# Queries' sums of squares behind the second values' projection, and the keys' halo copies ahead of the solver, in a two-layer hybrid decoder trunk

## What was changed

QSUM moves on TensorE from behind the keys' second convolution to behind the second values' projection, which itself stands behind `l16_p`; KHT takes its place ahead of it in bank `tb`. On DVE the matching `qn` moves behind the evacuation of PJ3. On POOL the two `halo_in` of the keys' tiles move from the start of the odd step to the even step before, ahead of the solver.

```diff
@@ -74,7 +74,7 @@
         a = (("PJ0", keys), ("PJ1", keys), ("CV0", keys), ("Z", tok), ("CV1", keys), ("PJ2", pre2), ("PJ3", pre2),
              ("GR", keys), ("VG", tok), ("CV2", pre2), ("CV3", pre2), ("XT", turn), ("ZG", tok), ("GT", keys),
              ("OP0", main), ("OP1", main))
-        tb = (("KTR", pre2), ("QSUM", pre2), ("KHT", main), ("KSUM", keys), ("OGT", main), ("VTR", pre2))
+        tb = (("KTR", pre2), ("KHT", main), ("QSUM", pre2), ("KSUM", keys), ("OGT", main), ("VTR", pre2))
         i0 = (("QK", pre2), ("L16P", pre2), ("L16Y", pre2), ("L32P", pre2), ("L64P", pre2), ("W", pre2))
         i1 = (("QK", pre2), ("L16Y", pre2), ("L32Y", pre2), ("L64Y", pre2), ("W", pre2))
     ra = (("ZM", main), ("O2", main), ("GA", main))
@@ -587,6 +587,9 @@
                         norm_scale_D(c)
                     if main:
                         norm_scale_G(c)
+                    if stages(it + 1)[4]:
+                        halo_in("PJ0", it + 1)
+                        halo_in("PJ1", it + 1)
                     if pre1:
                         e.wait_ge(S["vq_in"], 16 * (b + 1))
                         stepped(e.tensor_copy(out=Wq[:, 1:240:34], in_=Vq[:, 1:240:34]))
@@ -602,8 +605,6 @@
                 else:
                     b, k = (it + 1) // 2, (it + 3) // 2
                     if keys:
-                        halo_in("PJ0", it)
-                        halo_in("PJ1", it)
                         halo_out("PJ0", it)
                     if pre2:
                         e.wait_ge(S["v_out"], 32 * (b + 1))
@@ -989,23 +990,22 @@
                         token_major("Z", it, Z_)
                     if keys:
                         conv(it, 1)
-                    if pre2:
+                    if main:
+                        ga(c)
+                    if pre2:
+                        pj(it, 2, b, V_, 0)
+                        e.wait_ge(S["xy_in"], 32 * (b + 1))
+                        e.wait_ge(S["vmask_ready"], b + 1)
+                        l16_p(it)
+                    if main:
+                        kv(c)
+                    if pre2:
+                        pj(it, 3, b, V_, 256)
                         bank_free("tb", "QSUM", it)
                         e.wait_ge(S["sqq_ready"], b + 1)
                         for j in range(8):
                             ins = mm(TB[:, j:j + 1], sqs[:, j % 4, (j // 4) * 128:(j // 4 + 1) * 128], ones_bf[:])
                         ins.then_inc(S["tb_filled"], 1)
-                    if main:
-                        ga(c)
-                    if pre2:
-                        pj(it, 2, b, V_, 0)
-                        e.wait_ge(S["xy_in"], 32 * (b + 1))
-                        e.wait_ge(S["vmask_ready"], b + 1)
-                        l16_p(it)
-                    if main:
-                        kv(c)
-                    if pre2:
-                        pj(it, 3, b, V_, 256)
                         l16_xy(it, 0)
                         l16_xy(it, 1)
                     if keys:
@@ -1446,16 +1446,16 @@
                         for cc_ in range(2):
                             e.wait_ge(*filled("i%d" % cc_, "QK", it))
                             tt(attn[:, cc_], h4(I[cc_][:, :]), ET[:, cc_], ALU.mult).then_inc(S["i%d_read" % cc_], 1)
+                    if 0 <= c - 1 < NU:
+                        norm(c - 1)
+                    if main:
+                        ag_of(c)
+                        R_of(c)
+                    if pre2:
+                        raw_evac("PJ3", it)
                         e.wait_ge(*filled("tb", "QSUM", it))
                         e.tensor_scalar(out=qn[:, b % 2, :], in0=TB[:, 0:8], scalar1=EPS, scalar2=128.0 * 128.0 * EPS,
                                         op0=ALU.add, op1=ALU.mult).then_inc(S["tb_read"], 1)
-                    if 0 <= c - 1 < NU:
-                        norm(c - 1)
-                    if main:
-                        ag_of(c)
-                        R_of(c)
-                    if pre2:
-                        raw_evac("PJ3", it)
                         for cc_ in range(2):
                             i = 1 - cc_
                             e.wait_ge(*filled("i%d" % i, "L16Y", it))
```

More of the change, by code:

```diff
@@ L1008, in pe_prog @@
                         pj(it, 3, b, V_, 256)
+                        bank_free("tb", "QSUM", it)
+                        e.wait_ge(S["sqq_ready"], b + 1)
+                        for j in range(8):
+                            ins = mm(TB[:, j:j + 1], sqs[:, j % 4, (j // 4) * 128:(j // 4 + 1) * 128], ones_bf[:])
+                        ins.then_inc(S["tb_filled"], 1)
                         l16_xy(it, 0)
@@ L1448, in dve_prog @@
                             tt(attn[:, cc_], h4(I[cc_][:, :]), ET[:, cc_], ALU.mult).then_inc(S["i%d_read" % cc_], 1)
-                        e.wait_ge(*filled("tb", "QSUM", it))
-                        e.tensor_scalar(out=qn[:, b % 2, :], in0=TB[:, 0:8], scalar1=EPS, scalar2=128.0 * 128.0 * EPS,
-                                        op0=ALU.add, op1=ALU.mult).then_inc(S["tb_read"], 1)
                     if 0 <= c - 1 < NU:
@@ L1458, in dve_prog @@
                         raw_evac("PJ3", it)
+                        e.wait_ge(*filled("tb", "QSUM", it))
+                        e.tensor_scalar(out=qn[:, b % 2, :], in0=TB[:, 0:8], scalar1=EPS, scalar2=128.0 * 128.0 * EPS,
+                                        op0=ALU.add, op1=ALU.mult).then_inc(S["tb_read"], 1)
                         for cc_ in range(2):
```

## The program it belongs to

```python
def hybrid_layer(x, ...):                       # called DEPTH = 2 times, x <- result
    proj = jnp.einsum("btd,de->bte", x, w_in)
    (dn_q, dn_k, dn_v, dn_z, dn_b, dn_a,
     g_q, g_k, g_v, g_z, g_r) = _split(proj, IN_SIZES)
    dn_qkv = jax.nn.silu(causal_short_conv(jnp.concatenate([dn_q, dn_k, dn_v], axis=-1), conv_w))
    cq, ck, cv = _split(dn_qkv, (DN_KEY_WIDTH, DN_KEY_WIDTH, DN_WIDTH))
    q = l2norm(cq.reshape(bsz, t, DN_HEADS, DN_DK)) * (DN_DK ** -0.5)
    k = l2norm(ck.reshape(bsz, t, DN_HEADS, DN_DK))
...
    o_dn = gated_delta_rule_chunked(q, k, v, g, beta)   # per chunk: lower = I + strict(k_beta k^T * decay),
                                                        # [u, w] = triangular_solve(lower, rhs), state update
    o_dn = head_rms_norm(o_dn, dn_norm_g) * silu(dn_z)
...
    o_gla = gla_chunked(gq, gk, gv, log_f)
    o_gla = head_rms_norm(o_gla, gla_norm_g) * silu(g_z)
    y = jnp.einsum("bte,ed->btd", concatenate([o_dn, o_gla]), w_out)
    return layer_norm(DEEPNORM_ALPHA * x + y, ln_g, ln_b)
```

## The kernel as it stood

| what | value |
|---|---|
| time, median of 3 runs | 1269.81 us (1267.34 to 1271.68) |
| the profiled execution's own time | 1260.33 us |
| its span, slowest core | 1258.5 us |
| busy: PE, DVE, ACT, POOL | 997.6, 594.0, 540.6, 530.9 us |
| mean granted clock of the eight cores | 0.925 to 0.934 |
| chain that ended last, by engine | PE 35%, DMA 19%, POOL 17%, ACT 12%, issue 11% |
| PE idle before `l16_p` of the pair at 318 us; granted clock 318 to 320 us | 5.37 us; 0.50 |
| PE idle before `l16_p` of the pair at 390 us; granted clock 390 to 392 us | 1.53 us; 1.00 |
| the eight products of QSUM, one pair (start 383.95 us) | 0.34 us |
| longest single wait of PE for POOL's `raw` (halo) | 24.8 us |

### Profiler output for the unedited kernel

One profiled execution on the slowest core, in us unless ns is written; L12 is line 12 of the kernel. 1 busy time (PEld: TensorE's weight loads), 2 busy tenths in 40 slices (PEclk: granted clock), 3 DMA queues, 4 the chain that ended last, 5 costly groups with the idle time before them and its releaser, 6 DMA issues.

```text
span 1258.5 us, 34498 instructions; the slowest of 8 cores (1244.0 to 1258.5 us)
## 1 busy us (share of the span) xinstructions
PE 997.6 (79%) x12240; PEld 722.4 (57%) x12240; DVE 594.0 (47%) x1210; ACT 540.6 (43%) x1459; POOL 530.9 (42%) x1051
## 2 busy tenths in 40 slices
PE   1728889898888889897785886979898988898773
PEld 1516566565666566565553664756666667576441
DVE  0111455546364555545353353555546465565544
ACT  1402636364444636362361442635444554636241
POOL 7433352717144361728154225171625444352511
PEclk9868999999899999998897998999999999999896
DMA  9993131312113131434448273131221313131300
GB/s 98 164 131 81 29 81 29 97 28 50 52 45 82 45 82 29 95 63 67 101 79 125 58 145 81 29 84 26 58 61 44 81 45 73 37 73 30 80 35 34
DMA packets 143364, 85.76 MB, mean 68 GB/s; under 512 B 95552, under 2 KB 130400, under 8 KB 143200
## 3 DMA queue, kind: packets, MB, share of 16 engines
q1 hardware_dynamic: 115648, 56.17, 18.3%
q0 software_dynamic: 27552, 27.38, 15.8%
HBM read 83.13 MB, written 27.79 MB: 88 GB/s over the span
## 4 chain that ended last, share of the span: by engine, by line
PE 35%; DMA 19%; POOL 17%; ACT 12%; issue 11%; DVE 3%; SPq 2%; POOLq 1%; ACTq 0%; DVEq 0%
PE A L667 20%; PE I L667 11%; POOL s L365 10%; DMA XY<-wd 8%; DMA wd<-Xq 6%; ACT ET L1075 3%; POOL rs L365 2%; ACT L1075 2%; ACT gA L1075 2%; DMA convw<-conv_wt 2%; DMA vd<-V 2%; DVE xr L1273 2%; ACT og L1075 1%; DMA Vq<-vd 1%; ACT oT L1075 1%
## 5 line engine op out<-in xcount | busy, mean ns | idle before, releaser
L667 PE MATMUL A<-xT,w 128*128 128x256 bf16 (+1 forms) x2176 | 282.2, 286 | 32.1 <-ACT zD L1075 12.1
L667 PEld LDWEIGHTS A<-xT,w 128*128 128x128 bf16 (+1 forms) x2176 | 212.3, 102 | 77.1 <-issue 39.8
L667 PE MATMUL A<-w,xT 128*128 128x512 bf16 x768 | 195.1, 400 | 11.7 <-DMA w<-w_in 11.7
L667 PE MATMUL A<-raw,dgw 128*128 128x256 f32 x768 | 122.9, 304 | 56.4 <-POOL raw L462 43.4
L667 PEld LDWEIGHTS A<-raw,dgw 128*128 128x128 f32 x768 | 104.3, 198 | 66.0 <-issue 60.7
L667 PE MATMUL A<-w,oT 128*128 128x512 bf16 x512 | 120.7, 385 | 6.2 <-ACT zG L1075 2.7
L667 PEld LDWEIGHTS A<-w,xT 128*128 128x128 bf16 x768 | 73.2, 102 | 89.8 <-issue 25.9
L365 POOL TENSOR_TENSOR rs<-vv,mhalf 128x4 f32<-128x4 f32 x64 | 90.6, 1416 | 9.2 <-POOL vv L365 0.2
L1273 DVE SCALAR_TENSOR_TENSOR xr<-xr,A 128x512 f32<-128x512 f32 x64 | 43.5, 679 | 96.6 <-PE A L667 96.6
L667 PEld LDWEIGHTS A<-w,oT 128*128 128x128 bf16 x512 | 48.0, 99 | 69.2 <-issue 20.9
L470 POOL CAST halo<-raw 128x6 fp32r<-128x6 f32 x96 | 17.9, 186 | 164.7 <-DVE raw L1280 113.5
(11 more groups left out here) (183 smaller groups left out, 2164.9 us busy)
## 6 DMA issues: line engine op xcount, KB each, us to landing
xr<-x SPq DMA_DIRECT2D x32, 512.0 KB, 4.7
w<-w_in POOLq DMA_DIRECT2D x14, 1024.0 KB, 20.4
xa<-x POOLq DMA_DIRECT2D x32, 256.0 KB, 4.2
vd<-V SPq DMA_DIRECT2D x32, 256.0 KB, 2.6
XY<-wd SPq DMA_DIRECT2D x32, 256.0 KB, 5.2
x<-xr SPq DMA_DIRECT2D x16, 512.0 KB, 3.6
y<-xr SPq DMA_DIRECT2D x16, 512.0 KB, 2.8
w<-w_out POOLq DMA_DIRECT2D x4, 1024.0 KB, 25.5
```

What stands on the lines that cost most here:

```text
L667: return e.matmul(out, lhsT=lhsT, rhs=rhs, start=start, stop=stop)
```

## On the chip

Run time went up by 1.8%.

| | before | after |
|---|---|---|
| time, median | 1269.84 us | 1293.24 us |
| ratio of after to before | | 1.0182, 95% interval 1.0159 to 1.0206 |
| profiled execution's own time | 1260.33 us | 1293.73 us |
| mean granted clock of the eight cores | 0.925 to 0.934 | 0.905 to 0.918 |

The medians are over all timed executions, the ratios over those alone in which no die ran at a markedly lower granted clock than the other. The execution profiled before was about 10 us faster than the median of its kernel.

A forecast was written before the change was run, and what follows sets the result against it. The prediction took the solver, not TensorE, as the bound. About 12 us of copies and sums on the chain plus about 15 us of lowered clock made 27 us: likeliest 1296 us, range 1276 to 1310 us.

The forecast's parts named there:

- a chain without slack: From the solver's result landing in XY through the rest of the odd step and the even step to the next solver start.
- the removed waits would be given back at XY: TensorE's waits ahead of XY, 43.4 us for halos and 24.4 us for squares, only become longer waiting at XY.
- The way to a faster kernel: Halo waits not given back at XY: 43.4 us off against 12 added, about 1239 us; chance of faster 0.10.
- The halo copies ahead of the solver: Two copies put onto the chain ahead of the solver: 0.33 us of work, 0.45 us with their waits.
- The sums of squares behind XY: The queries' sums put onto the chain behind XY: 0.34 us at full clock.
- The clock: Half clock behind the longer XY wait slows products and projection by 2.2 us a pair; taken as 1 on average, about 15.
- seven of 15 pairs: Pairs of steps said to be undisturbed before the change; the XY wait was to grow in every pair.
- the total of 27 us: Sum over 15 pairs: 12 us of copies and sums on the chain plus 15 us for the clock.

## Review

### Why the prediction was right

The kernel became 1.8% slower, 1293.24 us against 1269.84. The main cause is TensorE's clock behind its wait for the solver's result XY. The change took away waits of TensorE for GpSimd ahead of XY. The result did not come earlier (11.6 us from the solver's end to TensorE's start on it, before and after), so TensorE reached XY earlier and idled there 5.8 us in an ordinary pair of steps instead of 1.3 (medians over 80 such pairs, ten of each core). The granted clock behind that wait fell to 0.50 (1.2 GHz) for part or all of the work in 79 of 80 ordinary pairs, instead of 26 of 80. That half speed lies on the chain: the products and the projection behind XY ended 1.53 us later, of 2.2 us in all up to the next solver start. With 40 products of a projection computed a second time in that idle time, and nothing else altered in the changed kernel, the granted clock stayed at 1.00 (2.4 GHz) in 56 of the 80 pairs, the products behind XY took 1.09 us in such a pair instead of 1.93, and the kernel took 1277.38 us: 16 us of the 23 came back.

The Trainium skill describes this for another matmul kernel in "TensorE: Matmul & The Clock Gate", section "HAM oscillation — how this bites in real kernels": a wait for a DMA lets the gate close, and the tile behind the wait starts at the low rate each time. The trace agrees, with 0.50 granted behind a wait of 5.55 us.

Step by step:

- That the solver, its two DMA steps and the work behind them form a chain without slack held. From the start on XY to the next solver start 44.22 us became 46.42, the solver took 0.17 us less, and the period of a pair grew by 1.94 us, 23.3 us over the 12 ordinary pairs.
- That the removed waits would be given back at XY held: 43.4 us for halos and 24.4 us for squares went, and the wait at XY grew from 35.8 to 139.9 us in all, to 5.8 us in an ordinary pair, where 5 or 6 were forecast. The way to a faster kernel, in which the one long halo wait of 24.8 us is saved, did not come: in that pair, the first, the wait at XY grew from 2.8 to 35.0 us.
- The halo copies ahead of the solver were put at 0.45 us a pair. They put the solver's start off by 0.55, and the solver behind them took 0.17 less, so 0.38 remains. With that move alone the kernel took 1276.66 us, 0.5% more; 0.28 us a pair of that is the clock, which was lowered behind XY in 41 of 80 pairs instead of 26.
- The sums of squares behind XY were put at 0.34 us, the whole span of the eight products. They added 0.17 us up to the next group of products and show as 0.19 us on the chain, since they overlap what follows: this term was sized twice too high.
- The clock was put at 1 us a pair, from 2.2 us where it falls and seven of 15 pairs in which it did not fall before. It measured 1.53 us: this term was sized too low. The seven are those of the slowest core; over all eight cores the clock was not lowered in 54 of 80 ordinary pairs before, and 2.2 us in 54 of 80 is 1.5 us. That the total of 27 us came as near to 23 is in part luck: the errors of single terms offset each other, and counting 15 pairs at a flat rate took in the three with the weight loads.
- What stands on the chain is not what makes the move of the sums costly. With the sums moved but kept ahead of XY, so that nothing was added behind it, the kernel still took 1285.45 us, 1.1% more than before; with them behind it, 1292.66 us.

Not settled: the three pairs in which the second layer's weights are loaded took 246.2 us together in the execution profiled before, and 253 to 255 us in the profiles of all five later kernels. One profile each can't tell whether that is the change or the fast execution before; the ordinary pairs alone give the 23 us that the timed runs show.

### What to carry to other kernels

Removing a wait that is followed by a later, binding wait did not save time here; it gathered the idle time at the binding one. Behind the longer idle time TensorE's granted clock fell (79 of 80 pairs), so it matters where the idle time stands. In pieces ahead of work that has slack the slow stretch is free: in this kernel before, the first values' projection ahead of XY took 2.72 us on average, against 1.91 after, and the time was not on the chain. In one piece right ahead of the chain it is paid. If such a wait can't be shortened, try slack work of TensorE directly ahead of it (here that gave 16 us back), and look at the granted clock behind the wait before and after a reordering.

### What the runs showed of the hardware beyond what was expected

- Repeating 40 products in the idle time cost little, if anything: from the solver's end to TensorE's start on XY it took 12.07 us instead of 11.63, but with the sums moved alone, and nothing repeated, it took 11.89. It brought the mean granted clock of the cores from 0.905 to 0.918 up to 0.940 to 0.945, above the kernel before (0.925 to 0.934), although TensorE did about 4.4 us more work in each pair.
- With the halo move alone a wait of 2.79 us was followed by a projection at 3.45 us, and 0.60 us later, behind XY, the clock was full again: the products took 1.09 us. The slow stretch had passed while TensorE was waiting anyway.
